# The end of a hybrid recurrence and convolution layer, reordered: last conv channels in the output's block order, three output tiles opened in the last slot, the last tile finished by halves

**Profiler page.** The page is one execution under the profiler, slowest core; times in us unless marked ns, Lnnn a source line. Parts: engine busy times, 40 slices in busy tenths (PEclk is TensorE's granted clock), DMA queues, the critical chain, the costliest instruction groups (busy, mean ns, idle before and its releaser), DMA issues.

```text
span 1000.7 us, 22191 instructions; the slowest of 8 cores (995.4 to 1000.7 us)
## 1 busy us (share of the span) xinstructions
PE 932.1 (93%) x6880; PEld 541.1 (54%) x6880; DVE 671.6 (67%) x1188; ACT 555.9 (56%) x920; POOL 400.1 (40%) x549
## 2 busy tenths in 40 slices
PE   6779999979989999999999999999999999799996
PEld 1157777757745545555555555555555555344442
DVE  0046766656865668888888888888888888534533
ACT  1266766673455546666766666666666666312222
POOL 0223222320013236455464555546455464434342
PEclk9889999998999999999999999999999999899999
DMA  8997265390050015216025134043043035624442
GB/s 259 288 238 164 86 134 132 54 169 2 2 173 7 7 22 79 39 22 111 13 36 92 18 61 68 17 65 59 18 70 54 17 65 90 142 85 142 144 148 105
DMA packets 63122, 87.47 MB, mean 87 GB/s; under 512 B 37536, under 2 KB 37536, under 8 KB 62112
## 3 DMA queue, kind: packets, MB, share of 16 engines
q1 hardware_dynamic: 48208, 56.69, 19.6%
q0 software_dynamic: 14800, 29.36, 18.4%
HBM read 98.62 MB, written 8.39 MB: 107 GB/s over the span
## 4 chain that ended last, share of the span: by engine, by line
PE 84%; POOL 4%; ACT 3%; DMA 3%; issue 2%; DVE 2%; SPq 1%; ACTq 0%; DVEq 0%; POOLq 0%
PE pb L639 44%; PE pb L780 11%; PE pb L748 6%; PE pb L321 5%; PE pb L303 4%; PE pb L254 2%; POOL s_xt L479 2%; PE pb L264 2%; DMA s_W<-w_ss 2%; PE pb L668 1%; PE pb L632 1%; DMA s_wpa<-w_pa 1%; ACT s_junk L337 1%; PE pb L657 1%; POOL s_W L479 1%
## 5 line engine op out<-in xcount | busy, mean ns | idle before, releaser
L639 PE MATMUL pb<-s_hT_own,s_wc 128*128 128x512 bf16 x1024 | 238.8, 381 | 1.8 <-DVE s_gate_bc L988 1.8
L639 PE MATMUL pb<-s_hT_own,s_wh 128*128 128x512 bf16 x1024 | 235.8, 379 | 0.0
L639 PEld LDWEIGHTS pb<-s_hT_own,s_wc 128*128 128x128 bf16 x1024 | 98.0, 98 | 109.8 <-issue 6.4
L639 PEld LDWEIGHTS pb<-s_hT_own,s_wh 128*128 128x128 bf16 x1024 | 97.7, 98 | 106.7
L1183 POOL TENSOR_SCALAR s_acc<-s_u,s_convw 128x512 f32<-128x512 f32 x32 | 22.9, 716 | 183.3 <-PE pb L692 170.3
L780 PE MATMUL pb<-s_hT_own,s_ymixT 128*128 128x512 bf16 x384 | 89.5, 382 | 2.0 <-POOL s_ymixT L1140 0.9
L321 PE MATMUL pb<-s_wpa,s_hTp 128*128 128x128 bf16 x1024 | 69.6, 232 | 0.0
L303 PE MATMUL pb<-s_hTp,s_wpa 128*128 128x512 bf16 x256 | 62.3, 387 | 7.2 <-DMA s_wpa<-w_pa 7.1
L1115 POOL TENSOR_SCALAR s_SpF<-s_UF,s_rF 128x128 bf16<-128x128 f32 x120 | 44.7, 373 | 58.4 <-DVE s_UF L926 55.9
L321 PEld LDWEIGHTS pb<-s_wpa,s_hTp 128*128 128x128 bf16 x1024 | 67.1, 105 | 1.2 <-issue 0.6
L748 PEld LDWEIGHTS pb<-s_wh,s_hT_own 128*128 128x128 bf16 x1024 | 60.9, 99 | 11.4 <-issue 4.1
(11 more groups left out here) (159 smaller groups left out, 1871.3 us busy)
## 6 DMA issues: line engine op xcount, KB each, us to landing
s_wh<-w_hd POOLq DMA_DIRECT2D x8, 1280.0 KB, 12.2
s_wc<-w_cv POOLq DMA_DIRECT2D x8, 1024.0 KB, 10.2
s_W<-w_ss SPq DMA_DIRECT2D x7, 1024.0 KB, 16.6
s_xt<-x_pre SPq DMA_DIRECT2D x12, 512.0 KB, 17.3
s_xt<-x_own SPq DMA_DIRECT2D x12, 512.0 KB, 7.8
s_wc<-x_own SPq DMA_DIRECT2D x11, 512.0 KB, 3.7
out<-s_wc SPq DMA_DIRECT2D x11, 512.0 KB, 2.6
s_wpa<-w_pa POOLq DMA_DIRECT2D x8, 512.0 KB, 11.6
```

The source lines that it names most:

```text
L639: mm = e.matmul(bank[:, :], lhsT=w[:, j, :], rhs=hT_own[:, b, j, :], start=(j == 0), stop=(j == KD - 1))
```

**Starting point.**

| what | value |
|---|---|
| median of 3 runs | 1003.28 us (1001.4 to 1142.38) |
| profiled execution, its own time | 1001.74 us |
| span of the slowest core in it | 1000.7 us (cores 995.4 to 1000.7) |
| TensorE busy | 932.1 us, 93% |
| VectorE / ScalarE / GpSimd busy | 671.6 / 555.9 / 400.1 us |
| chain that ended last: TensorE | 84% |
| granted clock, 840 to 860 / 860 to 870 / 870 to 880 / 880 to 980 us | 0.99 / 0.68 / 0.83 / 1.00 |
| TensorE busy in 860 to 870 / 870 to 880 / 880 to 890 / 990 to 1001 us | 8.24 / 8.04 / 10.00 / 1.21 us |

**Task.**

```python
p = h @ w_in[l]                                   # h: normalized, modulated x
o, _, _ = bidir_scan(q, kf, kb, v, gf, gb, s_f, s_b)
y_hg = hgrn_out(o, p[..., 4 * HG_WIDTH:HG_COLS], hg_onorm_w[l], x.dtype)   # rmsnorm per head * silu(gate)
# conv branch: h, bg, cg, gate are four column groups of p
u = cg * h
v = conv3(u.reshape(b_, rows, GRID_W, ch), w).reshape(b_, t_, ch)
y_cv = bg * v * jax.nn.silu(gate)
y = jnp.concatenate([y_hg, y_cv], axis=-1) @ w_out[l]     # 2048 -> 1024
x = x + gate[:, None] * y
return rmsnorm(x, final_norm_w)
```

**Patch.** The end is reordered in five ways. The conv units of the last channel group run through the blocks in the order in which the output takes them (`blkc`). Slot 32 on TensorE has an order of its own: the conv projections h, cg and bg move ahead, and three output tiles are opened in it with 15 of their 16 matmuls each; their last matmuls come at its end. In `MORD` the seventh head joins the eighth at the end. The buffers that the slabs, the residual inputs and the last tiles use are dealt out anew, with the waits of their loads. The last output tile is finished by halves: residual of one half on GpSimd, of the other on VectorE, squares and stores by halves.

```diff
@@ -569,6 +569,11 @@
+        def blkc(m):
+            return blk2(m) if m // 4 == NCC - 1 else blk1(m)
         def dF(hd):
@@ -586,11 +591,12 @@
                 kinds = [("gt", m)] * CV + [("g", n)] * P1 + [("z0", n)] * P1 + [("z1", n)] * P1 + [("q", n)] * P1 + \
-                    [("h", m)] * CV + [("v", n)] * P1 + [("cg", m)] * CV + [("bg", m)] * CV + [("one", t)] * (t >= 0)
+                    [("h", m)] * CV + [("v", n)] * P1 + [("cg", m)] * CV + [("bg", m)] * CV + \
+                    [("out", 0), ("out", 1)] * (s == U1) + [("one", t)] * (t >= 0) + [("out", 2)] * (s == U1)
             else:
-                for x in range(8):
+                for x in range(3 if s == NE else 0, 8):
                     kinds.append(("out", 8 * (s - NE) + x))
-                    if x == 4 and t < U1:
+                    if x == (5 if s == NE else 4) and t < U1:
                         kinds.append(("one", t))
@@ -609,18 +615,18 @@
-        wog = [wh[0][:, 0:4 * D]] + [hT_own[:, b, :, :].rearrange("p j t -> p (j t)") for b in range(3)]
+        hTb = [hT_own[:, b, :, :].rearrange("p j t -> p (j t)") for b in range(4)]
+        wog = [wh[0][:, 0:4 * D], wc[0][:], hTb[2], hTb[3]]
         wo4 = [w.rearrange("p (m d) -> p m d", m=4) for w in wog]
-        hT3 = hT_own[:, 3, :, :].rearrange("p j t -> p (j t)")
-        yt = [wh[1][:, 0:2 * D].bitcast(F32), wh[1][:, 2 * D:4 * D].bitcast(F32), hT3[:, 0:2 * D].bitcast(F32)]
-        junk3 = hT3[:, 2 * D:4 * D].bitcast(F32)
-        xr = [wc[0][:, 0:2 * D].bitcast(F32), wc[0][:, 2 * D:4 * D].bitcast(F32),
+        yt = [wh[1][:, 0:2 * D].bitcast(F32), wh[1][:, 2 * D:4 * D].bitcast(F32), hTb[0][:, 0:2 * D].bitcast(F32)]
+        junk3 = hTb[0][:, 2 * D:4 * D].bitcast(F32)
+        xr = [hTb[1][:, 0:2 * D].bitcast(F32), hTb[1][:, 2 * D:4 * D].bitcast(F32),
               BB[:].rearrange("p a b -> p (a b)")[:, 0:D]]
...
         tiles = [4 * blk2(U1 - 4 + j) + i for j in range(4) for i in range(4)]
-        MORD = list(range(NH - 1)) + list(range(NH, NM)) + [NH - 1]
+        MORD = list(range(NH - 2)) + list(range(NH, NM)) + [NH - 2, NH - 1]
@@ -690,6 +696,28 @@
                 e.matmul(bank[:, :], lhsT=ones_b[:], rhs=sq, start=True, stop=True).then_inc(S["p_one"], 1)
+            def out_mm(q, k):
+                mi, i, hf = MORD[k], tiles[q // 2], q % 2
+                return e.matmul(bank_of("out", q)[:, :], lhsT=ymixT[:, mi, i * 128:(i + 1) * 128],
+                                rhs=wo4[mi // 4][:, mi % 4, hf * HALF:(hf + 1) * HALF], start=(k == 0), stop=(k == NM - 1))
+            def out_open(q):
+                take_bank(e, "out", q)
+                if q % 8 == 0:
+                    e.wait_ge(S["g_yc"], U1 - 3 + q // 8)
+                for k in range(NM - 1):
+                    if q == 0 and MORD[k] % 4 == 0:
+                        e.wait_ge(S[f"d_wo{MORD[k] // 4}"], 16)
+                    if q == 0 and MORD[k] == NH - 2:
+                        e.wait_ge(S["g_y"], U1 - 4)
+                    out_mm(q, k)
+            def out_close(q):
+                if q % 8 == 0:
+                    e.wait_ge(S["g_y"], U1 - 3 + q // 8)
+                out_mm(q, NM - 1).then_inc(S["p_out"], 1)
@@ -719,10 +747,26 @@
                 if CV:
-                    cc, bm, wv = m // 4, blk1(m), wc4[(m // 4) % 2]
+                    cc, bm, wv = m // 4, blkc(m), wc4[(m // 4) % 2]
                     if m % 4 == 0:
...
                     proj("gt", m, wv[:, 3], bm)
+                if s == U1:
+                    proj("h", m, wv[:, 0], bm)
+                    proj("cg", m, wv[:, 2], bm)
+                    outer_G(n - 1, t)
+                    scores(t, 0)
+                    proj("bg", m, wv[:, 1], bm)
+                    out_open(0)
+                    scores(t, 1)
+                    outer_F(n - 1, t)
+                    heads_out(t)
+                    out_open(1)
+                    sumsq(t)
+                    out_open(2)
+                    for q in range(3):
+                        out_close(q)
+                    continue
                 if P1 and s > 0:
@@ -766,28 +810,19 @@
                 P2 = t < U1
-                for x in range(8):
-                    q = 8 * j + x
-                    i, hf = tiles[q // 2], q % 2
-                    bank = take_bank(e, "out", q)
-                    for k, mi in enumerate(MORD):
-                        if q == 0 and mi % 4 == 0:
-                            e.wait_ge(S[f"d_wo{mi // 4}"], 16)
-                        if q == 0 and mi == NM - 1:
-                            e.wait_ge(S["g_yc"], U1)
-                        if x == 0 and mi == NH - 1:
-                            e.wait_ge(S["g_y"], U1 - 3 + j)
-                        mm = e.matmul(bank[:, :], lhsT=ymixT[:, mi, i * 128:(i + 1) * 128], rhs=wo4[mi // 4][:, mi % 4, hf * HALF:(hf + 1) * HALF],
-                                      start=(k == 0), stop=(k == NM - 1))
-                    mm.then_inc(S["p_out"], 1)
-                    if P2 and x == 1:
+                x_GA, x_B, x_O, x_one = (2, 3, 4, 5) if j == 0 else (1, 2, 3, 4)
+                for x in range(2 if j == 0 else 0, 8):
+                    if j > 0 or x > 2:
+                        out_open(8 * j + x)
+                        out_close(8 * j + x)
+                    if P2 and x == x_GA:
                         outer_G(U1, t)
                         scores(t, 0)
-                    if P2 and x == 2:
+                    if P2 and x == x_B:
                         scores(t, 1)
-                    if P2 and x == 3:
+                    if P2 and x == x_O:
                         heads_out(t)
-                    if P2 and x == 4:
+                    if P2 and x == x_one:
                         sumsq(t)
@@ -901,7 +936,19 @@
                 rstd_rows(4 * j + 2)
-            rstd_rows(NCO - 1)
+            p, k = NCO - 1, (NCO - 1) % 3
+            e.wait_ge(S["g_yx"], p + 1)
+            e.activation(out=junk3[:, 0:HALF], in_=yt[k][:, 0:HALF], func=AF.Square, accum_out=fs[:, 0, 0:1]).then_inc(S["a_fsq"], 1)
+            e.wait_ge(S["a_fsq"], p + 1)
+            e.activation(out=fs[:, 1, 0:1], in_=fs[:, 0, 0:1], func=AF.Identity, scale=1.0 / D, bias=EPS).then_inc(S["a_fh"], 1)
+            e.wait_ge(S["v_yx"], 1)
+            e.activation(out=junk3[:, HALF:D], in_=yt[k][:, HALF:D], func=AF.Square, accum_out=fs[:, 0, p:p + 1]).then_inc(S["a_fsq"], 1)
+            e.wait_ge(S["a_fsq"], p + 2)
+            e.wait_ge(S["a_fh"], 1)
+            e.activation(out=fs[:, 1, p:p + 1], in_=fs[:, 0, p:p + 1], func=AF.Ln, scale=1.0 / D, bias=fs[:, 1, 0:1]).then_inc(S["a_fln"], 1)
+            e.wait_ge(S["a_fln"], p + 1)
+            e.activation(out=fs[:, 2, p:p + 1], in_=fs[:, 1, p:p + 1], func=AF.Exp, scale=-0.5).then_inc(S["a_frs"], 1)
@@ -965,11 +1012,13 @@
-            def taps(m):
-                cc = m // 4
+            def bg_gate(m):
                 e.wait_ge(S["p_bg"], m + 1)
...
                 e.tensor_tensor(out=cgt[m % 2][:], in0=bank_of("bg", m)[:, :], in1=cgt[m % 2][:], op=ALU.mult).then_inc(S["v_t3"], 1)
+            def add_taps(m):
+                cc = m // 4
                 e.wait_ge(S["g_acc"], m + 1)
@@ -1056,8 +1106,9 @@
-            taps(U1 - 1)
+            bg_gate(U1 - 1)
             finish(NE - 5)
+            add_taps(U1 - 1)
             e.wait_ge(S["v_gate"], NHALF)
@@ -1068,14 +1119,17 @@
                 gated(4 * j, 1)
+                if j == 0:
+                    gated(1, 0)
                 if P2:
...
                     mask_scores(t, 0)
-                gated(4 * j + 1, 0)
+                gated(4 * j + 1, 1 if j == 0 else 0)
                 if P2:
...
                 scaled(4 * j)
-                gated(4 * j + 1, 1)
+                if j > 0:
+                    gated(4 * j + 1, 1)
                 gated(4 * j + 2, 0)
@@ -1084,7 +1138,17 @@
                 gated(4 * j + 3, 1)
-            scaled(NCO - 1)
+            p, k = NCO - 1, (NCO - 1) % 3
+            e.wait_ge(S["v_yt"], 2 * p + 2)
+            e.wait_ge(S[f"d_xr{k}"], 16 * (p // 3 + 1))
+            e.tensor_tensor(out=yt[k][:, HALF:D], in0=yt[k][:, HALF:D], in1=xr[k][:, HALF:D], op=ALU.add).then_inc(S["v_yx"], 1)
+            e.wait_ge(S["a_frs"], p + 1)
+            e.wait_ge(S[f"d_out{k}"], 16 * (p // 3))
+            for hf in range(NHALF):
+                hs = slice(hf * HALF, (hf + 1) * HALF)
+                e.scalar_tensor_tensor(out=ot[k][:, hs], in0=yt[k][:, hs], scalar=fs[:, 2, p:p + 1], in1=fw_bc[:, hs],
+                                       op0=ALU.mult, op1=ALU.mult).then_inc(S["v_ot"], 1)
@@ -1162,10 +1226,16 @@
                     load_wo(0)
-                if s >= U1 - 2:
-                    e.wait_ge(S["p_bg"], s - 1)
-                    e.wait_ge(S["p_v2"], s - 1)
-                    load_wo(s - U1 + 3)
+                if s == U1 - 2:
+                    e.wait_ge(S["p_bg"], U1 - 4)
+                    load_wo(1)
+                if s == U1 - 1:
```

(34 more changed lines are left out.)

**Forecast.** TensorE was taken to bound the kernel's end; 2 to 3 us lost before the third tile's end and 2 to 2.5 us won behind the last matmul sum to zero: 1003 us, range 994 to 1007.

**After the run.** Change in run time: +0.64%.

The changed kernel took 1009.21 us (median of 4 runs, 1008.61 to 1009.58) against 1003.47 us, a ratio of 1.0064 with a 95% interval of 1.0044 to 1.0083: slower by 5.7 us, and outside the range that was given (994 to 1007). Medians here are over all executions, and the ratios leave out the few in which the cores of a die ran at a lower clock, which is why 1009.21 over 1003.47 is not quite 1.0064.

The account below looks back on a forecast made before the run.

Parts of the forecast that it names:

- In-order program: In the first opened tile: second scores, outer products and head's output stand behind the slab's wait; TensorE idle about 10 us.
- Landing near 873 us: Fourth slab of output weights, still issued at 856.9 us, lands only at about 873.3 us; TensorE asks near 863 us.
- the loss from the landing on: From slab landing to the three tiles' closing: ends about 888 us against 885.4 in the old order, 2 to 3 us lost.
- the terms of the sum: Landing to closing matmuls: 2.2, 0.8, 2.3, 1.0, 3.2, 0.2, 3.2, one or two, 0.7 us.
- The wait for the gate: After the second and third tiles' fifteen matmuls: one or two us for the gate that closes the tiles.
- a slab that lands by 863 us: Rival at the first tile: the slab lands early, up to 9 us come back, some 993 us; one chance in four.
- a clock at half speed through the second and third tile: Strongest way to slower: half speed through tiles two and three, 6.4 us more, 1010 us; slower given 0.02.
- The gain behind the last matmul: Last tile by halves: residual 2.35 us becomes about 0.7, square loses about half of 1.16; 2 to 2.5 us won.

**Why the prediction was wrong.**

- **Main cause of the measured outcome.** The new order makes TensorE ask for the fourth slab of output weights in the middle of the first opened tile, 9 us before the slab lands, and puts the head's last work behind that request. On all eight cores TensorE stood there for 8.2 to 10.6 us, and the work behind the wait ran at half speed (granted clock 0.50 from 870 to 880 us on the slowest core). With the slab issued 7.7 us earlier and nothing else moved, this wait was gone and the kernel took 997.47 us instead of 1009.21, faster than the kernel before the change (0.9939 of it).
- **In-order program: right.** The prediction said that TensorE would be idle for about 10 us because scores, outer products and head output stand behind the wait. The scores' mask was done at 864.0 us and the scores ran at 876.01 us. With the first tile opened behind the head's output the kernel took 1003.05 us instead of 1009.21. The Trainium skill (TensorE: Matmul & The Clock Gate, section "The mechanism") says that matmuls start and end strictly in the order of the program; the trace agrees, with those 12 us.
- **Landing near 873 us: right on the clock of the span, but it was no given.** The prediction took the slab's landing as set by its issue. With the norm weights and three residual inputs held until the slab had landed, it took 8.6 us instead of 14.7, and the kernel 1002.07 us. The Trainium skill (DMA: Bandwidth & Descriptors, section "Queues, rings and completion order") says that each DMA engine takes turns between the queues that have work for it; the 6 us fit that, but no run here shows the turns themselves. And some of the match was luck: counted from the sum of squares of slot 31, the slab landed 18.8 us on, where the rows that the forecast read gave 20.5, and this hid part of what the next step missed.
- **The step that failed: the loss from the landing on.** The prediction summed the terms from the landing to the closing of the three opened tiles to about 15 us, let all behind them run at full speed, and called the loss 2 to 3 us. The stretch on TensorE from the sum of squares of slot 31 to the last matmul grew by 7.0 us (138.2 to 145.2, median of eight cores; 7.1 on the slowest). On the slowest core the terms of the sum took 17.8 us, from the landing (873.8 us) to the third closing matmul (891.6 us). The prediction expected the clock to fall, but priced only the first five matmuls at half speed: the head's output took 1.86 us instead of 1.0, and the fifteen matmuls of the second tile 3.67 instead of 3.2. The wait for the gate, behind which the tiles are closed, was 2.17 us against one or two, with a table load of 1.28 us on ScalarE in its chain, and 0.26 us passed between the last scaled copy of the states and the head's output. The states themselves took the 2.3 us of the forecast (877.06 to 879.36 us). Counted from the sum of squares, the third closing matmul came some 4 us later than the old order's third tile without the next unit's share (36.6 us against 32.6).
- **What lies behind the three tiles was not in the sum at all.** On the slowest core TensorE then waited another 0.42 us for a bank that VectorE had to empty, the clock fell a second time, and the fourth tile took 5.30 us instead of 3.45. A further 0.8 us went to a mask of a later head unit. Together these are 3.1 us, more than the whole loss that was forecast, and with the 4 us they make up the 7.1. The clock fell the second time on three cores of eight. On the other five the fourth tile took 3.6 us, but the second one 4.1 to 5.2 instead of 3.7 to 3.8, and the stretch was as long (145.1 to 145.9 us against 144.8 to 145.5).
- **The two rivals that it named.** For a slab that lands by 863 us it forecast some 993 us. With the slab issued 7.7 us earlier it had landed at 856.4 us, and the kernel took 997.47 us: some 6 us under the kernel before and not 10. Three of the eight cores still lost the clock for a while there (134.3 to 136.0 us in the stretch, against 132.1 to 132.4 on the other five); no run splits the rest. For a clock at half speed through the second and third tile it forecast 1010 us, above its own range. The measured 1009.21 us lies beside that number, but not by that way: on the slowest core the third tile's fifteen matmuls took 3.2 us, as at full speed, and the second tile lost 0.5 us.
- **The gain behind the last matmul: right.** Forecast 2 to 2.5 us; the stretch fell from 9.48 to 7.06 us, and the kernel before with the halves alone took 1000.95 us (0.9984).
- **What stays open.** The two stretches give 4.7 of the 5.7 us on the slowest cores; the missing 1 us is within the interval of the ratio (4.4 to 8.3 us), and no run places it.

**What to carry to other kernels.**

Before work is moved ahead on an engine that runs in order, look up when each of its operands lands, and what stands behind it in that engine's program: a wait moves with the work, and everything behind it waits too. Move the load forward with the work: here one load issued 7.7 us earlier turned a loss of 5.7 us into a gain of the same size. And price what follows a long wait at the low clock until the rows show otherwise: here 9 us of waiting cost 13.

**What the runs showed of the hardware that was not expected.**

With the fourth slab of output weights issued 7.7 us earlier, cores with nearly the same waits were given different clocks. TensorE of core 3 waited 2.7, 2.2, 0.8 and 0.4 us between the sum of squares of slot 31 and the last matmul and kept full speed; core 1 waited 2.8, 2.2, 0.8 and 0.8 us and fell to half speed (2.4 to 1.2 GHz) for part of it. Stretches of 10 us, core 3 and then core 1 (the column ahead of the last two is the granted clock):

```profile
860.00:870.00 10.00, 7.74 (x47) 3.84 (x47) 3.14 (x7) 3.11 (x4) 1.87 (x5) 1.00 0.03 4
870.00:880.00 10.00, 8.14 (x46) 4.02 (x47) 6.81 (x12) 1.48 (x4) 8.17 (x8) 1.00 0.07 13
```

```profile
860.00:870.00 10.00, 7.25 (x44) 3.65 (x43) 3.19 (x7) 0.60 (x1) 1.21 (x4) 0.83 0.24 72
870.00:880.00 10.00, 7.83 (x36) 3.61 (x34) 5.68 (x9) 2.51 (x3) 4.53 (x6) 0.83 0.01 3
```

From the sum of squares of slot 31 to the last matmul core 3 took 132.1 us and core 1 136.0. So in this execution waits of 2 to 3 us cost nothing beside themselves on one core, and some 3 us more on another. Cores 2 and 4 lost the clock for a while too (134.6 and 134.3 us), and core 4 was the slowest; no run shows what decides it.
